# Attention in a decoder trunk: scores in three buffers, P turned two and mixed three steps behind, and another order within a step

**Trace summary.** One profiled execution on the slowest core, in us unless ns is written; L12 is line 12 of the kernel. 1 busy time (PEld: TensorE's weight loads), 2 busy tenths in 40 slices (PEclk: granted clock), 3 DMA queues, 4 the chain that ended last, 5 costly groups with the idle time before them and its releaser, 6 DMA issues.

```text
span 1068.3 us, 15738 instructions
## 1 busy us (share of the span) xinstructions
PE 1031.9 (97%) x5742; PEld 847.3 (79%) x5742; DVE 580.1 (54%) x680; ACT 229.8 (22%) x498; POOL 700.1 (66%) x563
## 2 busy tenths in 40 slices
PE   4889999999999999999999998999999999999996
PEld 2778788888888888888887776888888888888886
DVE  8995246587415614722855786468771372274125
ACT  5774211111000000000321777221110010010011
POOL 7996776597767766766656230488776676676660
PEclk9799999999999999999999998999999999999999
DMA  6113232232223332232222110132322223233312
GB/s 243 34 33 108 92 118 98 79 103 95 98 98 99 98 98 99 98 99 96 92 89 96 43 40 21 41 118 98 112 92 98 94 98 99 98 98 99 98 60 79
DMA packets 35889, 97.50 MB, mean 91 GB/s; under 512 B 11136, under 2 KB 13696, under 8 KB 35584
## 3 DMA queue, kind: packets, MB, share of 16 engines
q1 hardware_dynamic: 35840, 96.81, 27.6%
HBM read 92.34 MB, written 2.10 MB: 88 GB/s over the span
## 4 chain that ended last, share of the span: by engine, by line
PE 89%; DVE 5%; ACT 3%; issue 2%; SPq 0%; DMA 0%; DVEq 0%; ACTq 0%
PE ps L1171 24%; PE ps L1173 23%; PE ps L1172 23%; PE ps L1132 2%; PE ps L1134 2%; PE ps L1133 2%; PE ps L1314 1%; PE ps L1099 1%; PE ps L1302 1%; PE ps L1328 1%; PE ps L1111 1%; PE ps L1061 1%; PE ps L1234 1%; PE ps L1233 1%; PE ps L1232 1%
## 5 line engine op out<-in xcount | busy, mean ns | idle before, releaser
L414 POOL TENSOR_TENSOR w_lo<-raw,w_hi 128x1024 fp32r<-128x1024 f32 x164 | 415.0, 2530 | 13.7
L1171 PE MATMUL ps<-hid,w_hi 128*128 128x512 f32 x704 | 275.8, 392 | 0.0
L1172 PE MATMUL ps<-hid,w_hi 128*128 128x512 f32 x704 | 274.0, 389 | 0.0
L1173 PE MATMUL ps<-hid,w_lo 128*128 128x512 f32 x704 | 274.0, 389 | 0.0
L343 POOL TENSOR_TENSOR gate_sb<-gate_sb 128x1 f32<-128x1 f32 x164 | 41.0, 250 | 316.9 <-PE ps L1173 275.7
L1171 PE MATMUL ps<-act,w_hi 128*128 128x512 f32 x464 | 180.6, 389 | 0.0
L1172 PE MATMUL ps<-act,w_hi 128*128 128x512 f32 x464 | 180.5, 389 | 0.0
L1173 PE MATMUL ps<-act,w_lo 128*128 128x512 f32 x464 | 180.5, 389 | 0.0
L411 POOL TENSOR_SCALAR w_hi<-raw 128x1024 fp32r<-128x1024 f32 x164 | 173.3, 1057 | 0.0
L1171 PEld LDWEIGHTS ps<-hid,w_hi 128*128 128x128 f32 x704 | 132.1, 188 | 30.7 <-issue 3.2
L1173 PEld LDWEIGHTS ps<-hid,w_lo 128*128 128x128 f32 x704 | 132.1, 188 | 27.7
(11 more groups left out here) (215 smaller groups left out, 1096.6 us busy)
## 6 DMA issues: line engine op xcount, KB each, us to landing
raw<-panels_in SPq DMA_DIRECT2D x164, 512.0 KB, 3.3
xy<-xu_in SPq DMA_DIRECT2D x4, 512.0 KB, 8.1
out<-h SPq DMA_DIRECT2D x8, 256.0 KB, 2.2
prm<-prm_in SPq DMA_DIRECT2D x1, 1280.0 KB, 6.1
h<-x_rows_in SPq DMA_DIRECT2D x1, 1280.0 KB, 13.5
h<-x_rows_in SPq DMA_DIRECT2D x1, 768.0 KB, 7.2
dd<-dd_in SPq DMA_DIRECT2D x1, 256.0 KB, 6.3
toep<-k_even SPq DMA_DIRECT2D x4, 64.0 KB, 2.3
```

Of the source, the lines that this page charges most:

```text
L414: nc.gpsimd.tensor_tensor(w_lo[:, s, :], raw[:, s % 2, :], w_hi[:, s, :].bitcast(F32), ALU.subtract).then_inc(w_split, 1)
L1171: mm(ps[:, bank, :], w_hi[:, s, w], x[:, 0, k, :], start=(k == 0), stop=False)
L1172: mm(ps[:, bank, :], w_hi[:, s, w], x[:, 1, k, :], start=False, stop=False)
L1173: last = mm(ps[:, bank, :], w_lo[:, s, w], x[:, 0, k, :], start=False, stop=(k == KT - 1))
```

**Starting point.**

| what | value |
|---|---|
| median of 3 runs | 1070.73 us (1067.73 to 1071.03) |
| the profiled execution's own time | 1070.07 us |
| its span in the profile | 1068.3 us |
| PE busy | 1031.9 us, 97% of the span |
| DVE busy | 580.1 us, 54% |
| ACT busy | 229.8 us, 21.5% (229.8 / 1068.3) |
| POOL busy | 700.1 us, 66% |
| mean granted TensorE clock | 0.988 of full speed |

**Task.**

```python
def block_fn(args):                    # one block of 128 queries
    n, qb, kb, vb = args               # keys: the block before and this one
    s = jnp.einsum('bqkgd,bskd->bkgqs', qb, kb) * scale
    s = jnp.where(valid, s, -jnp.inf)  # causal, window 128
    m = jnp.maximum(jnp.max(s, axis=-1), sink)
    p = jnp.exp(s - m[..., None])
    denom = jnp.sum(p, axis=-1) + jnp.exp(sink - m)
    return jnp.einsum('bkgqs,bskd->bqkgd', p / denom[..., None], vb)
...
return o @ w_o + b_o
```

**Change tried.** The scores and their small companions (maximum, its negative, sum, reciprocal) get three buffers in place of two. P is turned two steps behind the scores (one before) and mixed three behind (two before); the copies of the turned P and the split of the mix move with it. Within a TensorE step the order becomes scores, mix, turn, dense unit (scores, dense unit, mix, turn before). The W_o tiles that stand beside the steps are dealt out anew: no dense unit in step 11, two tiles in each of steps 12 to 15, and four tiles in steps 16, 17 and 18. The buffers of the turned P and of the mixed result stay two each.

```diff
+DEEP = 3
...
-        s_sb = sb("s_sb", [P, 2, 4, 2 * BLK + 1], where=over)
+        s_sb = sb("s_sb", [P, DEEP, 4, 2 * BLK + 1], where=over)
...
-        mx = sb("mx", [P, 2, 4], where=over)
+        mx = sb("mx", [P, DEEP, 4], where=over)
...
# ScalarE
-            skewed([(turned, 2), (o_hi, 3), (norm_p, 1), (exps, 0)])
+            skewed([(turned, 3), (o_hi, 4), (norm_p, 1), (exps, 0)])
...
# VectorE
-            skewed([(turned, 2), (denominators, 1), (maxima, 0), (o_low, 3), (next_queries, 0)])
+            skewed([(turned, 3), (denominators, 1), (maxima, 0), (o_low, 4), (next_queries, 0)])
...
# TensorE
-            early, middle = range(0, 4), range(4, 6)
             beside = {Q: [(query_unit, 2 + (Q + 1) // 2, first_half if Q % 2 else second_half)]
                       for Q in range(2 * (KT - 2) - 1)}
             last_quad = QUADS * NBLK - 1
-            beside[last_quad - 4] = [(out_unit, 0, early)]
-            beside[last_quad - 3] = [(out_unit, 1, early)]
-            beside[last_quad + 1] = [(out_unit, 2, early), (out_unit, 0, middle)]
-            beside[last_quad + 2] = [(out_unit, 3, early), (out_unit, 1, middle)]
+
+            beside[last_quad - 3] = [(out_unit, 0, range(0, 2))]
+            beside[last_quad - 2] = [(out_unit, 0, range(2, 4))]
+            beside[last_quad - 1] = [(out_unit, 1, range(0, 2))]
+            beside[last_quad] = [(out_unit, 1, range(2, 4))]
+            middle = range(4, 6)
+            beside[last_quad + 1] = [(out_unit, 0, middle), (out_unit, 1, middle)]
+            beside[last_quad + 2] = [(out_unit, 2, range(0, 4))]
+            beside[last_quad + 3] = [(out_unit, 3, range(0, 4))]
...
-            skewed([(scores, 0), (dense, None), (mix, 2), (turn_p, 1)])
+            skewed([(scores, 0), (mix, 3), (turn_p, 2), (dense, None)])
```

More of the change, by code:

```diff
@@ L198, in build @@
         v_sb = sb("v_sb", [P, NBLK, NKV * HD], where=over)
-        s_sb = sb("s_sb", [P, 2, 4, 2 * BLK + 1], where=over)
+        s_sb = sb("s_sb", [P, DEEP, 4, 2 * BLK + 1], where=over)
         mask = sb("mask", [P, 2 * BLK], where=over)
-        mx = sb("mx", [P, 2, 4], where=over)
-        negm = sb("negm", [P, 2, 4], where=over)
-        den = sb("den", [P, 2, 4], where=over)
-        rden = sb("rden", [P, 2, 4], where=over)
+        mx = sb("mx", [P, DEEP, 4], where=over)
+        negm = sb("negm", [P, DEEP, 4], where=over)
+        den = sb("den", [P, DEEP, 4], where=over)
+        rden = sb("rden", [P, DEEP, 4], where=over)
         over.close()
@@ L599, in exps @@
             def exps(Q):
-                u, n, q = Q // NBLK, Q % NBLK, Q % 2
+                u, n, r = Q // NBLK, Q % NBLK, Q % DEEP
                 a.wait_ge(m_step, 3 * Q + 3)
@@ L603, in exps @@
                 for j in range(4):
-                    act_fn(s_sb[:, q, j, at], s_sb[:, q, j, at], ACT.Exp, bias=negm[:, q, j:j + 1],
-                           accum_out=den[:, q, j:j + 1]).then_inc(p_exp, 1)
+                    act_fn(s_sb[:, r, j, at], s_sb[:, r, j, at], ACT.Exp, bias=negm[:, r, j:j + 1],
+                           accum_out=den[:, r, j:j + 1]).then_inc(p_exp, 1)
             def norm_p(Q):
-                u, n, q = Q // NBLK, Q % NBLK, Q % 2
+                u, n, r = Q // NBLK, Q % NBLK, Q % DEEP
                 a.wait_ge(rden_done, Q + 1)
                 for j in range(4):
-                    act_fn(s_sb[:, q, j, window(n)], s_sb[:, q, j, window(n)], ACT.Copy,
-                           scale=rden[:, q, j:j + 1]).then_inc(p_norm, 1)
+                    act_fn(s_sb[:, r, j, window(n)], s_sb[:, r, j, window(n)], ACT.Copy,
+                           scale=rden[:, r, j:j + 1]).then_inc(p_norm, 1)
             def turned(Q):
@@ L979, in maxima @@
             def maxima(Q):
-                u, n, q = Q // NBLK, Q % NBLK, Q % 2
+                u, n, r = Q // NBLK, Q % NBLK, Q % DEEP
                 sink = COLS("sink")[:, 4 * u:4 * u + 4]
-                ts(s_sb[:, q, :, 2 * BLK:], sink.unsqueeze(2), 1.0, None, ALU.mult).then_inc(m_step, 1)
+                ts(s_sb[:, r, :, 2 * BLK:], sink.unsqueeze(2), 1.0, None, ALU.mult).then_inc(m_step, 1)
                 v.wait_ge(s_mm, Q + 1)
-                tt(s_sb[:, q, :, window(n)],
+                tt(s_sb[:, r, :, window(n)],
                    ps[:, 0:2, :].rearrange("p e (t m) -> p (e t) m", t=2)[:, :, window(n)],
@@ L989, in maxima @@
                 v.wait_ge(m_step, 3 * Q + 1)
-                nc.vector.tensor_reduce(mx[:, q], s_sb[:, q, :, window(n).start:], AX.X, ALU.max).then_inc(m_step, 1)
+                nc.vector.tensor_reduce(mx[:, r], s_sb[:, r, :, window(n).start:], AX.X, ALU.max).then_inc(m_step, 1)
                 v.wait_ge(m_step, 3 * Q + 2)
-                ts(negm[:, q], mx[:, q], -1.0, None, ALU.mult).then_inc(m_step, 1)
+                ts(negm[:, r], mx[:, r], -1.0, None, ALU.mult).then_inc(m_step, 1)
             def denominators(Q):
-                u, n, q = Q // NBLK, Q % NBLK, Q % 2
+                u, n, r = Q // NBLK, Q % NBLK, Q % DEEP
                 v.wait_ge(p_exp, 4 * Q + 4)
-                nc.vector.reciprocal(rden[:, q], den[:, q]).then_inc(rden_done, 1)
+                nc.vector.reciprocal(rden[:, r], den[:, r]).then_inc(rden_done, 1)
             def turned(Q):
@@ L1313, in turn_p @@
                         at = (j % 2) * 2 * BLK + b * BLK
-                        last = turn(ps[:, 4 + j // 2, at:at + BLK], s_sb[:, q, j, b * BLK:(b + 1) * BLK], ident)
+                        last = turn(ps[:, 4 + j // 2, at:at + BLK], s_sb[:, r, j, b * BLK:(b + 1) * BLK], ident)
                 last.then_inc(pt_mm, 1)
```

**Outcome.** The edit cost 2.0% of the run time.

The changed kernel takes 1089.88 us (median of five runs, 1089.53 to 1091.29) against 1069.01 us before (five runs, 1067.73 to 1071.03), a ratio of 1.0195 with a 95% interval of 1.0183 to 1.0207: 20.9 us slower, where 1078 us had been forecast and 1084 us was the upper end of the range. In the changed kernel every line behind the constant DEEP stands one number further down, so L604 of before is L605.

What follows compares the result with a forecast made beforehand. The prediction took TensorE to bound the attention, its matmuls plus its gaps. Its terms, -7 + 6 + 6 + 2.5 = +7.5 us, gave 1078 us, with a range of 1070 to 1084 us.

Steps and rivals of the forecast that it cites:

- VectorE's copy of the turned P comes behind the query projection: Steps 3, 5, 7, 9 and 11: the mix waits 1.0 us, 1.4 us with handovers, in each.
- mixes 9, 11, 12 and 13 wait behind ScalarE's exponentials: End of the attention: ScalarE's copy of the turned P stands behind exponentials, so these mixes wait, 6 us.
- the gaps at both ends of the kernel before go, with its slow clock: Start and end of the attention: gaps of 1.44 and 3.07 us and 2.6 us of lower clock, about 7 us saved.
- the term of about 6 us for steps 3 to 11: Odd steps 3 to 11: mix waits for VectorE's copy of the turned P after the dense unit, about 6 us.
- a clock that falls again: End of the attention: the granted clock falls again with the mixes' waits, costing 2 to 3 us.

**Why the prediction was wrong.**

The way was right, the size was not: 7.5 us slower was forecast, and 20.9 us were measured (1089.88 against 1069.01 us). The main cause is the order within a TensorE step. The mix stands right behind the scores, before the dense unit, and waits for the copies of the turned P. With the old order (scores, dense unit, mix, turn) put back alone, and three buffers, greater depth and new spread kept, the kernel took 1069.22 us, 0.9985 of the kernel before (0.9974 to 0.9997).

- Forecast: VectorE's copy of the turned P comes behind the query projection, so the mix waits 1.0 to 1.4 us in steps 3, 5, 7, 9 and 11. Right for steps 5 to 11, which waited 1.32, 1.05, 1.32 and 1.12 us. Step 3, with the first mix, waited 4.59 us.
- Forecast: mixes 9, 11, 12 and 13 wait behind ScalarE's exponentials, 6 us in all. Right, 3.29 + 0.87 + 0.61 + 2.11 = 6.88 us. The scores of step 12, which were not in the sum, waited 1.22 us more.
- Forecast: the gaps at both ends of the kernel before go, with its slow clock, about 7 us. Too hopeful: only the waits before a turn, 0.81 + 0.77 + 0.74 us, went for good; longer ones came elsewhere. At the start, 2.21 us of gaps became 6.15. The first mix needs a copy that ScalarE does behind the exponentials of block 2, and those came late. VectorE's copy came hardly sooner: with ScalarE's moved ahead of the exponentials, the first mix still waited 3.90 us, for VectorE's.
- The step that failed is the term of about 6 us for steps 3 to 11. It counted VectorE's queue and left ScalarE's out, although the forecast used that for steps 12 to 16. The late end of the query projection in an even step also delays VectorE's maxima of the next block, so its exponentials, so ScalarE's copy behind them: the mixes of steps 6, 8 and 10 waited 0.68, 1.83 and 0.71 us. The term came to 4.81 + 3.22 us and the 4.59 us of the first mix, 12.6 us in place of 6. With ScalarE's copy alone moved ahead of the exponentials the kernel took 1080.90 us (1.0097), with VectorE's moved as well 1077.54 us (1.0065): ScalarE's place was worth about 10 us, VectorE's 3.3 us more. The 8 us that are left over the old order are not split further. The trace of that kernel shows the mix waiting 5.8 us for the low part of an earlier mix at the end of VectorE's queue, in four of five cases behind a VectorE operation of 128x4 that lasted 2.0 to 2.1 us beside a GpSimd pass and 0.14 us elsewhere.
- Forecast: 2 to 3 us for a clock that falls again. Too small. The granted clock fell four times, with waits of 4.59, 1.83, 3.29 and 2.11 us, to 0.51 over a stretch of 5 us at the lowest. By busy time times missing clock this cost 8.1 us, against 2.6 before. Eight turns took 1.97 us in the slow stretches and 1.09 us elsewhere. The Trainium skill, page "TensorE: Matmul & The Clock Gate", Part 1, has two levels of that clock, 1.2 and 2.4 GHz; the trace agrees, with a lowest stretch of 0.51, near the lower level. A wait was priced by its length, but each long one also made the matmuls behind it slower.

The sum with the measured terms is -5.3 - 2.6 (gaps and clock of before) + 22.3 + 8.1 = +22.5 us, for a measured +20.9; the scores' waits, 1.06 + 0.50 + 1.22 us, stood in no term of the forecast. The new spread of W_o's tiles was no part of it: with the old spread put back alone the kernel stayed at 1091.64 us (1.0197).

**What to carry to other kernels.**

Before a consumer is moved forward in one engine's order, follow each of its inputs through the in-order queue of the engine that makes it, and ask what that engine has to finish first; do this for all the producers and for two steps in a row, since a wait in one step makes the producers of the next late. A large independent unit is worth most between the work that starts a chain and the work that needs its end. More buffers and a greater skew gained little by themselves: 1.6 us under the old order. And ask what a third engine will run beside the producers at that moment: here a GpSimd pass over 128x1024 started 1.35 us after the dense unit of step 4 ended (607.38 to 608.73 us), just when VectorE came to its row.

**What the runs showed of the hardware.**

A VectorE operation of 128x4 can take nearly as long as a GpSimd pass over 128x1024. From the timeline of the changed kernel (start, us):

```profile
590.54 2.34 POOL L415 TENSOR_TENSOR w_lo<-raw,w_hi 128x1024 fp32r<-128x1024 f32 x1
590.80 2.10 DVE L993 TENSOR_SCALAR negm<-mx 128x4 f32<-128x4 f32 x1
...
592.93 0.51 ACT L605 ACTIVATE s_sb<-s_sb,negm 128x257 f32<-128x257 f32 x1 [2.87 <-DVE negm L993]
```

The negative of the maxima takes 0.17 us elsewhere; here it took 2.10 and ended at 592.90, when the GpSimd pass did (592.88). This is what held up the exponentials of block 2, and with them part of the 4.59 us of the first mix. The kernel before had it too (1.74 us at 592.21), and there TensorE's next wait was 0.77 us. The copy of the sinks (L983) shows the same, 0.14 us or 1.5 to 2.2, for example in step 5:

```profile
608.73 2.41 POOL L415 TENSOR_TENSOR w_lo<-raw,w_hi 128x1024 fp32r<-128x1024 f32 x1
...
609.65 1.51 DVE L983 TENSOR_SCALAR s_sb<-col 128x4 f32<-128x4 f32 x1
```

All six long ones in the changed kernel end within 0.05 us of a GpSimd pass. The Trainium skill, page "SBUF — State Buffer", section "SBUF: two separate sides", says that a pair of ports which VectorE and GpSimd share is locked for one of them at a time: of a GpSimd operation and a VectorE operation that uses the pair (in a two-port mode, or with two inputs in SBUF) the first to start holds it for its whole instruction, and the other blocks fully. The trace agrees in the order of the starts and the common end; in which mode the VectorE operations ran, no trace shows. No run here took the GpSimd pass away.

The other surprise is the clock. Behind a wait of 1.83 us the stretch from 630 to 635 us was granted 0.66. With the old order a wait of 1.71 us, until 646.43, left it at 1.00:

```profile
645.00:650.00 5.00, 3.57 (x34) 2.81 (x35) 2.90 (x10) 5.00 (x19) 0.00 (x0) 1.00 0.00 0
```
